# Keys written already turned out of their product, and the rotary key turned once and spread over the heads

## The edit

The columns of the key and value weights are put in another order while they are split, all keys first, then all values. The keys' product is then made with the weights as the stationary side, so that it comes out with the key's dimensions on the partitions, two heads to 128 rows; it is copied to `kT`. The rotary key is scaled by GpSimd into `krx`, turned by two transposes ahead of the query product, copied by VectorE for the first pair of heads and spread by GpSimd over the other three pairs. Even heads have rows 0 to 95 (64 plain, 32 rotary), odd heads 128 rows (32 of zeros, 32 rotary, 64 plain), and the queries are laid out to match. In the loop only the queries are turned and copied (256 columns). VectorE's split of chunk 7, the second half of the y weights, now stands ahead of its copies of keys and values.

```diff
+        kT = sb("kT", [P, 2, N_HEADS // 2, SEQ])
+        qcat = xn[:, :, 0:N_HEADS * P].rearrange("p b (h d) -> p b h d", h=N_HEADS)
+        q_pairs = xn[:, :, 0:N_HEADS * P].rearrange("p b (h d) -> p b h d", h=N_HEADS // 2)
+        krx = gg[:, 0, :].rearrange("p (b d) -> p b d", b=NB)
+        def keys_first(t):
+            return t.rearrange("p (h w d) -> p w h d", h=N_HEADS, w=2)
+        def in_two(t):
+            return t.rearrange("p (w h d) -> p w h d", h=N_HEADS, w=2)
+        def head_rows(h):
+            return P if h % 2 else QK
...
 # GpSimd
+                pool.memset(krx[:, :, 0:QK_ROPE], 0.0)
                 pool.wait_ge(rope_key_ready, l + 1)
                 for b in range(NB):
-                    ins = pool.tensor_scalar(kcat[:, b, :, QK_NOPE:], kr[:, b, :].unsqueeze(1).to_broadcast([P, N_HEADS, QK_ROPE]),
+                    ins = pool.tensor_scalar(krx[:, b, QK_ROPE:3 * QK_ROPE].rearrange("p (k d) -> p k d", k=2),
+                                             kr[:, b, :].unsqueeze(1).to_broadcast([P, 2, QK_ROPE]),
                                              rstd[:, b:b + 1], None, ALU.mult)
+                ins.then_inc(rope_key_scaled, 1)
+                pool.wait_ge(rope_key_copied, l + 1)
+                for rows_at, odd in ((slice(0, 64), 1), (slice(64, 96), 0)):
+                    ins = pool.tensor_copy(kT[rows_at, odd, 1:, :],
+                                           kT[rows_at, odd, 0, :].unsqueeze(1).to_broadcast([rows_at.stop - rows_at.start, N_HEADS // 2 - 1, SEQ]))
                 ins.then_inc(rope_key_spread, 1)
...
 # ScalarE
-                for b in range(NB):
-                    src = bk[4 + b][:].rearrange("p (h d) -> p h d", h=4)
-                    act.activation(kcat[:, b, 4:8, 0:QK_NOPE], src[:, :, 0:QK_NOPE], ACT.Copy)
-                    ins = act.activation(vv[:, b, 4:8, :], src[:, :, QK_NOPE:], ACT.Copy)
-                ins.then_inc(high_heads_copied, 1)
+                for odd in range(2):
+                    half = slice(64 * odd, 64 * odd + 64)
+                    act.activation(kT[half, odd, 2:4, :], bk[3][half, :].rearrange("p (t n) -> p t n", t=2), ACT.Copy)
+                act.activation(vv[:, 1, :, :], bk[5][:].rearrange("p (h d) -> p h d", h=N_HEADS), ACT.Copy).then_inc(high_heads_copied, 1)
...
 # VectorE
-                lo(first, 5, KVL // P * w_ukv.shape[2])
+                dve.wait_ge(hi_made, first + 6)
+                dve.tensor_tensor(in_two(w_lo[:, s, 0:KV]), keys_first(raw[:, raw_slot(first, 5), 0:KV]),
+                                  in_two(w_hi[:, s, 0:KV]).bitcast(F32), ALU.subtract).then_inc(lo_made, 1)
+                dve.wait_ge(rope_key_turned, l + 1)
+                dve.tensor_copy(kT[0:64, 1, 0, :], bk[3][0:64, SEQ:])
+                dve.tensor_copy(kT[64:96, 0, 0, :], bk[3][64:96, SEQ:]).then_inc(rope_key_copied, 1)
...
+                lo(first, 7)
                 dve.wait_ge(used, first + 6)
-                for b in range(NB):
-                    src = bk[2 + b][:].rearrange("p (h d) -> p h d", h=4)
-                    dve.tensor_copy(kcat[:, b, 0:4, 0:QK_NOPE], src[:, :, 0:QK_NOPE])
-                    ins = dve.tensor_copy(vv[:, b, 0:4, :], src[:, :, QK_NOPE:])
-                ins.then_inc(low_heads_copied, 1)
-                lo(first, 7)
+                for odd in range(2):
+                    half = slice(64 * odd, 64 * odd + 64)
+                    dve.tensor_copy(kT[half, odd, 0:2, :], bk[2][half, :].rearrange("p (t n) -> p t n", t=2))
+                dve.tensor_copy(vv[:, 0, :, :], bk[4][:].rearrange("p (h d) -> p h d", h=N_HEADS)).then_inc(low_heads_copied, 1)
...
-                    dve.tensor_copy(qkT[:, h % 2, :], bk[h % 2][0:QK, :]).then_inc(qk_copied, 1)
+                    n = head_rows(h)
+                    dve.tensor_copy(qT[0:n, h % 2, :], bk[h % 2][0:n, 0:SEQ]).then_inc(qk_copied, 1)
...
 # TensorE
-                pe.wait_ge(rope_key_ready, l + 1)
+                pe.wait_ge(rope_key_scaled, l + 1)
+                for b in range(NB):
+                    ins = pe.transpose(bk[3][0:QK, SEQ + b * P:SEQ + (b + 1) * P], krx[:, b, 0:QK], ident[:])
+                ins.then_inc(rope_key_turned, 1)
...
+                pe.wait_ge(rope_key_copied, l + 1)
-                for j in range(2):
-                    for b in range(NB):
-                        m = slice(b * P, (b + 1) * P)
-                        n = slice(j * 512, (j + 1) * 512)
-                        ins = three(bk[2 + 2 * j + b][:], c_hi[:, QT, m], c_lo[:, QT, m], w_hi[:, s, n], w_lo[:, s, n],
-                                    start=True, stop=True)
+                for t in range(N_HEADS // 2):
+                    m = slice(t * P, (t + 1) * P)
+                    three(bk[2 + t // 2][:, (t % 2) * SEQ:(t % 2 + 1) * SEQ], w_hi[:, s, m], w_lo[:, s, m],
+                          c_hi[:, QT, :], c_lo[:, QT, :], start=True, stop=True)
+                for b in range(NB):
+                    m = slice(b * P, (b + 1) * P)
+                    ins = three(bk[4 + b][:], c_hi[:, QT, m], c_lo[:, QT, m], w_hi[:, s, KV:2 * KV], w_lo[:, s, KV:2 * KV],
+                                start=True, stop=True)
...
+                    d = slice(QK_NOPE, QK_NOPE + P) if h % 2 else slice(0, QK)
                     for b in range(NB):
-                        pe.transpose(bk[h % 2][0:QK, b * P:(b + 1) * P], qcat[:, b, h, :], ident[:])
-                    for b in range(NB):
-                        ins = pe.transpose(bk[h % 2][0:QK, SEQ + b * P:SEQ + (b + 1) * P], kcat[:, b, h, :], ident[:])
+                        ins = pe.transpose(bk[h % 2][0:head_rows(h), b * P:(b + 1) * P], q_pairs[:, b, h // 2, d], ident[:])
```

More of the change, by code:

```diff
@@ L126, in trunk @@
         ts = sb("ts", [P, LT, SEQ])
-        kcat = sb("kcat", [P, NB, N_HEADS, QK])
+        kT = sb("kT", [P, 2, N_HEADS // 2, SEQ])
         vv = sb("vv", [P, NB, N_HEADS, V_HEAD])
         cn = tr[:, 0:CT, :].rearrange("p t n -> p (t n)").rearrange("p (b n) -> p b n", b=NB)
-        qcat = xn[:, :, 0:N_HEADS * QK].rearrange("p b (h d) -> p b h d", h=N_HEADS)
+        qcat = xn[:, :, 0:N_HEADS * P].rearrange("p b (h d) -> p b h d", h=N_HEADS)
+        q_pairs = xn[:, :, 0:N_HEADS * P].rearrange("p b (h d) -> p b h d", h=N_HEADS // 2)
+        krx = gg[:, 0, :].rearrange("p (b d) -> p b d", b=NB)
         def heads_out(g, b):
-            c = N_HEADS * QK if g == 0 else 0
+            c = 512 if g == 0 else 0
             return xn[:, b, c:c + 4 * V_HEAD]
-        qkT = sb("qkT", [QK, 2, 2 * SEQ])
+        qT = sb("qT", [P, 2, SEQ])
         pr = sb("pr", [P, 2, 3 * P])
@@ L265, in trunk @@
         rope_key_ready = sem("rope_key_ready")
+        rope_key_scaled = sem("rope_key_scaled")
+        rope_key_turned = sem("rope_key_turned")
+        rope_key_copied = sem("rope_key_copied")
         rope_key_spread = sem("rope_key_spread")
@@ L856, in _ @@
                 ins.then_inc(latents_hi_made, 1)
-                hi(first, 5, KVL // P * w_ukv.shape[2])
+                KV = 2 * N_HEADS * V_HEAD
+                act.wait_ge(landed[raw_slot(first, 5)], 32 * raw_turn(first, 5))
+                act.wait_ge(used, first + 5 - SPLIT + 1)
+                act.activation(in_two(w_hi[:, split_slot(first, 5), 0:KV]), keys_first(raw[:, raw_slot(first, 5), 0:KV]),
+                               ACT.Copy).then_inc(hi_made, 1)
                 hi(first, 6)
@@ L862, in _ @@
                 for j in range(2):
-                    ins = act.activation(qcat[:, 1, 4 * j:4 * j + 4, :],
+                    ins = act.activation(qcat[:, 1, 4 * j:4 * j + 4, 0:QK],
                                          bk[6 + j][:, 0:4 * QK].rearrange("p (h d) -> p h d", h=4), ACT.Copy)
@@ L1103, in rope @@
                 step(ins)
+                if heads > 1:
+                    ra, rb = (r.rearrange("p (h k) d -> p h k d", k=2) for r in (ra, rb))
+                    dve.tensor_tensor(dst[:, :, :, 0:HALF], ra[:, :, :, 0:HALF], rb[:, :, :, HALF:], ALU.subtract)
+                    return dve.tensor_tensor(dst[:, :, :, HALF:], ra[:, :, :, HALF:], rb[:, :, :, 0:HALF], ALU.add)
                 dve.tensor_tensor(dst[:, :, 0:HALF], ra[:, :, 0:HALF], rb[:, :, HALF:], ALU.subtract)
@@ L1173, in _ @@
                 ins.then_inc(latents_lo_made, 1)
-                lo(first, 5, KVL // P * w_ukv.shape[2])
+                KV = 2 * N_HEADS * V_HEAD
+                s = split_slot(first, 5)
+                dve.wait_ge(hi_made, first + 6)
[4 more added lines that the diff above has]
+                dve.tensor_copy(kT[64:96, 0, 0, :], bk[3][64:96, SEQ:]).then_inc(rope_key_copied, 1)
                 def conv(j):
@@ L1203, in _ @@
                 for j in range(2):
-                    ins = dve.tensor_copy(qcat[:, 0, 4 * j:4 * j + 4, :],
+                    ins = dve.tensor_copy(qcat[:, 0, 4 * j:4 * j + 4, 0:QK],
                                           bk[j][:, 0:4 * QK].rearrange("p (h d) -> p h d", h=4))
@@ L1208, in _ @@
```

(21 more changed lines are left out.)

## The program it belongs to

```python
q = (rmsnorm(c_q, q_norm[l]) @ w_uq[l]).reshape(B, S, N_HEADS, QK_NOPE + QK_ROPE)     # 8 heads x (64 + 32)
kv = (rmsnorm(c_kv, kv_norm[l]) @ w_ukv[l]).reshape(B, S, N_HEADS, QK_NOPE + V_HEAD)  # 8 heads x (64 + 64)
q_nope, q_rope = q[..., :QK_NOPE], apply_rope(q[..., QK_NOPE:], cos[:, :, None, :], sin[:, :, None, :])
k_nope, v = kv[..., :QK_NOPE], kv[..., QK_NOPE:]
k_rope = apply_rope(k_rope, cos, sin)          # one rotary key, shared by the heads
s = (q_nope . k_nope + q_rope . k_rope) * scale, causal mask, softmax, times v
x = x + jnp.concatenate([lru_out, attn_out], axis=-1) @ w_out[l]
```

## The kernel as it stood

| | |
|---|---|
| median of 3 runs | 901.92 us (900.42 to 902.73) |
| profiled execution, its own time | 901.65 us |
| its span | 899.9 us |
| TensorE busy | 871.4 us (97%) |
| VectorE busy | 699.6 us (78%) |
| ScalarE busy | 575.0 us (64%) |
| GpSimd busy | 101.2 us (11%) |
| chain that ended last | PE 86%, DVE 7%, ACT 3%, issue 2%, POOL 1%, DMA 1% |

### Profiler output for the unedited kernel

One profiled execution on the slowest core, in us unless ns is written; L12 is line 12 of the kernel. 1 busy time (PEld: TensorE's weight loads), 2 busy tenths in 40 slices (PEclk: granted clock), 3 DMA queues, 4 the chain that ended last, 5 costly groups with the idle time before them and its releaser, 6 DMA issues.

```text
span 899.9 us, 12922 instructions
## 1 busy us (share of the span) xinstructions
PE 871.4 (97%) x4434; PEld 732.2 (81%) x4434; DVE 699.6 (78%) x771; ACT 575.0 (64%) x633; POOL 101.2 (11%) x142
## 2 busy tenths in 40 slices
PE   6998999999999999989999999999999999999995
PEld 6987888888887997778888888888888888888883
DVE  5897665544555697778988989889888898898996
ACT  6556553444444548467777777777777777777772
POOL 2233010000000406239100000000000000000301
PEclk9999999999999999989999999999999999999999
DMA  9608485555553442529999999999999999999991
GB/s 322 248 1 292 141 298 201 178 187 201 177 175 130 159 160 94 171 91 335 361 356 367 366 372 376 356 369 376 363 368 369 368 373 360 372 376 359 378 326 47
DMA packets 176814, 245.67 MB, mean 273 GB/s; under 512 B 10134, under 2 KB 149500, under 8 KB 176780
## 3 DMA queue, kind: packets, MB, share of 16 engines
q1 hardware_dynamic: 174156, 236.23, 76.9%
q0 software_dynamic: 1472, 5.28, 1.7%
q10 hardware_dynamic: 1152, 3.71, 1.1%
HBM read 238.37 MB, written 6.82 MB: 272 GB/s over the span
## 4 chain that ended last, share of the span: by engine, by line
PE 86%; DVE 7%; ACT 3%; issue 2%; POOL 1%; DMA 1%; DVEq 0%; POOLq 0%; SPq 0%; ACTq 0%
PE bank L1496 27%; PE bank L1498 26%; PE bank L1497 26%; DVE w_lo L1061 3%; PE bank L1892 2%; PE bank L1561 1%; ACT w_hi L784 1%; DMA raw<-in_w_in 1%; ACT pr L917 1%; PE bank L1519 1%; PE bank L1587 0%; PE bank L1741 0%; PE bank L1767 0%; ACT act_hi L806 0%; DVE pT L1247 0%
## 5 line engine op out<-in xcount | busy, mean ns | idle before, releaser
L1061 DVE TENSOR_TENSOR w_lo<-raw,w_hi 128x2048 fp32r<-128x2048 f32 (+3 forms) x224 | 508.6, 2279 | 107.2 <-ACT w_hi L784 106.9
L784 ACT ACTIVATE w_hi<-raw 128x2048 fp32r<-128x2048 f32 (+3 forms) x224 | 425.1, 1902 | 96.7 <-PE bank L1498 96.7
L1496 PE MATMUL bank<-w_hi,act_lo 128*128 128x512 f32 (+1 forms) x720 | 283.8, 394 | 5.9 <-DVE act_lo L1076 2.3
L1498 PE MATMUL bank<-w_hi,act_hi 128*128 128x512 f32 (+1 forms) x720 | 280.5, 390 | 0.0
L1497 PE MATMUL bank<-w_lo,act_hi 128*128 128x512 f32 (+1 forms) x720 | 279.6, 388 | 0.0
L1496 PEld LDWEIGHTS bank<-w_hi,act_lo 128*128 128x128 f32 x720 | 135.8, 189 | 36.0 <-issue 7.7
L1498 PEld LDWEIGHTS bank<-w_hi,act_hi 128*128 128x128 f32 x720 | 135.6, 188 | 27.5
L1497 PEld LDWEIGHTS bank<-w_lo,act_hi 128*128 128x128 f32 x720 | 135.8, 189 | 25.8
L1496 PE MATMUL bank<-w_hi,sm_lo 128*128 128x512 f32 (+1 forms) x336 | 135.7, 404 | 0.2 <-DVE sm_lo L545 0.2
L1498 PE MATMUL bank<-w_hi,sm_hi 128*128 128x512 f32 (+1 forms) x336 | 130.8, 389 | 0.0
L1497 PE MATMUL bank<-w_lo,sm_hi 128*128 128x512 f32 (+1 forms) x336 | 129.9, 387 | 0.0
(11 more groups left out here) (251 smaller groups left out, 782.9 us busy)
## 6 DMA issues: line engine op xcount, KB each, us to landing
raw<-in_expert_w_gate SPq DMA_DIRECT2D x112, 512.0 KB, 6.2
raw<-in_expert_w_up SPq DMA_DIRECT2D x112, 512.0 KB, 7.4
raw<-in_expert_w_down SPq DMA_DIRECT2D x112, 512.0 KB, 6.4
raw<-in_dense_w_gate SPq DMA_DIRECT2D x22, 512.0 KB, 3.8
raw<-in_dense_w_up SPq DMA_DIRECT2D x22, 512.0 KB, 4.8
raw<-in_dense_w_down SPq DMA_DIRECT2D x22, 512.0 KB, 4.4
raw<-in_w_in SPq DMA_DIRECT2D x16, 512.0 KB, 5.5
raw<-in_w_out SPq DMA_DIRECT2D x16, 512.0 KB, 4.6
```

What stands on the lines that cost most here:

```text
L784: act.activation(w_hi[:, split_slot(first, c), 0:width], raw[:, raw_slot(first, c), 0:width], ACT.Copy).then_inc(hi_made, 1)
L1061: dve.tensor_tensor(w_lo[:, s, 0:width], raw[:, raw_slot(first, c), 0:width], w_hi[:, s, 0:width].bitcast(F32), ALU.subtract).then_inc(lo_ ...
L1496: pe.matmul(o, a_l, b_h, start=start, stop=False, **k)
L1498: return pe.matmul(o, a_h, b_h, start=False, stop=stop, **k)
```

## Measured

Run time stayed within half a per cent, up by 0.20%.

The changed kernel took 902.77 us, the median of 16 runs (900.33 to 903.75), against 900.24 us for the kernel before in the 16 runs beside it (898.12 to 902.88). The ratio is 1.0020, with a 95% interval of 1.0011 to 1.0029: 0.2% slower, about 1.8 us (the means of the two sets lie 1.8 us apart, the medians 2.5). The number lies in the predicted range, but the direction was wrong: a small gain was forecast.

The account below looks back on a forecast made before the run. TensorE sets the pace until head 0, then VectorE and ScalarE are nearly full. Per layer +1.6 us wait, -0.7 us transposes, -1.6 us copies partly hidden: about -0.5 us, -1 us in all; 900.9 us, range 897 to 904.5.

Parts of the forecast that it names:

- TensorE wait 1.6 us at head 0: At the attention loop's start: VectorE's key and value copies end about 49.1 us, so TensorE waits some 1.6 us a layer.
- 0.7 us of transposes in its first rounds: First rounds of the attention loop: fewer TensorE transposes per head, a gain of 0.7 us a layer.
- shorter VectorE copies of the six later heads: In the attention loop: 256-column copies for 512 save 0.27 us a head, 1.6 us a layer, partly hidden by ScalarE.
- the giving back: In the attention loop: savings in transposes and VectorE copies outweigh TensorE's wait, net about -0.5 us a layer.
- the rotary key's copies: Ahead of the loop on VectorE: two copies of 0.34 us wait for TensorE and push the rest back some 1.1 us.
- The copies of keys and values: Ahead of the loop on VectorE: three 512-wide copies (3 x 0.60) for four 256-wide (4 x 0.34), plus 0.45 us.
- hiding only 0.2 us a layer: In the loop: ScalarE, 97% busy at 65 to 75 us, hides a part of the later heads' 1.6 us saving.
- The split's place: Ahead of head 0: key and value copies now stand behind VectorE's 2.28 us split, ending about 49.1 us.
- The rival with the clock: Both layers: TensorE's new wait lowers its granted clock for longer, giving 905.5 us; slower by over 0.3% had chance 0.18.
- The rival's other half: In the attention loop: the gain stays hidden behind ScalarE; with the lower clock 905.5 us, slower by over 0.3% 0.18.

## Afterwards

### Why the prediction was wrong

The prediction was 900.9 us, a gain of about 1 us; measured was a loss of 0.2% (ratio 1.0020, 1.0011 to 1.0029, about 1.8 us). Per layer it had TensorE wait 1.6 us at head 0 of the attention loop and had the loop give back 2.1 us: 0.7 us of transposes in its first rounds, and 1.4 us of the shorter VectorE copies of the six later heads. The wait came as forecast; the step that failed is the giving back.

**What sets the outcome.** In each layer VectorE reaches head 0 of the attention loop 1.75 us later than before (20.29 against 18.54 us after its copy of the row scale), and the loop gives back only half of it: head 6's exponentials are still 0.83 us late in both layers. The first scan behind the loop is about 0.85 us late in layer 0 and 0.5 us in layer 1, where the kernel before is held up by another 0.35 us ahead of the scan, for a reason that isn't known. That is some 1.3 us. With the two copies of the rotary key moved from VectorE to ScalarE, and nothing else changed, the kernel took 901.89 us and the ratio was 1.0001 (0.9986 to 1.0016), against 1.0021 (1.0009 to 1.0033) for the changed kernel on the same chip; in layer 1 head 0 and the scan came 0.6 us earlier. So VectorE's extra work and wait ahead of the loop is the main cause.

**The start of the loop: the mechanism was right, one term too small.** That the rotary key's copies would push VectorE back by 1.1 us was right (1.11 us in layer 1), and so was TensorE's wait (1.49 us against 1.6). The copies of keys and values were put at 3 x 0.60 us and took 3 x 0.69, so they added 0.75 and not 0.45 us to the 4 x 0.33 us before. A copy that begins at another partition than the one ahead of it did not overlap with it: 64-row copies of 512 columns started 0.69 us apart, while in the kernel before the next operation started 0.60 us after a 512-wide copy. The Trainium skill (VectorE: DVE Perf Modes, Two Vector instructions with no wait between them) states as a model that an instruction whose input or output starts in another group of 32 partitions than that of the last instruction that read or wrote the same memory is held until all earlier ones have finished. These copies agree with it, as do the rotary key's (0.43 us apart for 256 columns, instead of 0.34).

**The loop's saving: the step that failed.** The transposes were to bring 0.7 us in the first rounds; from VectorE's copy of head 0 (1.75 us late) to the exponentials of head 2 (1.31 us late) 0.44 us came back, transposes and copies together. The six later copies were to bring 1.4 us, 1.6 less a part hidden behind ScalarE; from head 2 to head 6 the lateness fell from 1.31 to 0.83 us, by 0.48 us, and that in two places only: ahead of head 3 (0.26 us) and ahead of head 5 (0.22 us). Three things took the rest.

- ScalarE fills whole intervals. From head 1 to 2 (3.06 us in both kernels), from head 3 to 4 (3.72 us) and from head 5 to 6 (1.82 us) it works without a pause on its exponentials and on the gates and splits laid between them. The profile before said so: ScalarE was busy 97% at 65 to 75 us, and the prediction named it but charged it with hiding only 0.2 us a layer. Between heads 4 and 5 the interval shrank from 2.76 to 2.54 us, and then ScalarE and VectorE were level: with ScalarE's 1.05 us tanh taken out of it, ScalarE idled 0.85 us for VectorE, and head 5 came no earlier.
- VectorE waits for TensorE. Behind its shorter copies of heads 2 and 5 it now waits 0.23 us for TensorE's scores, where it had no such wait before.
- VectorE's split of weights at head 3 runs beside GpSimd's products. It takes 3.33 us instead of 3.06 and ends 4.04 us after GpSimd's start, as it did before (4.05), so the 0.27 us of the shorter copy ahead of it is lost.

When VectorE was given 1.33 us of copies more at heads 3 to 6, head 6 and the scan came 0.35 us later and the ratio was 1.0025 (1.0012 to 1.0039) instead of 1.0021: three quarters of VectorE's time there is not on the path.

**The split's place mattered little.** The prediction made TensorE's new wait out of the key copies standing behind VectorE's 2.28 us split of the second half of the y weights. With the split put back behind them TensorE turned head 0 without a wait and then idled 1.24 us for the split; the scan came 0.2 us earlier a layer. That kernel's ratio was 1.0001 (0.9988 to 1.0015), but its runs had a higher mean clock (0.9907 against 0.9893). At equal clock it lies 0.6 us below the changed kernel, with a standard error of 0.25 us, by the straight line told next.

**The rival with the clock was wrong in its cause.** The prediction's strongest case for a loss was that TensorE's new wait lowers the granted clock for longer. In two traces each, the clock fell in two of four loops of the kernel before and in one of four loops of the changed one, and there some 24 us after the new wait. One fall to half clock (1.2 GHz) costs 1.1 us in the loop (57.38 against 56.24 us for the same kernel and layer) and is why single traces mislead: the changed kernel's first span was the shorter one, 899.1 against 899.9 us. A straight line of time over mean granted clock, with one slope for all kernels (0.45 us per 0.001), puts the changed kernel 1.2 us above the kernel before at equal clock (standard error 0.17 us) and the one with the key copies on ScalarE 0.2 us below it (0.23). The rival's other half, that the loop's gain stays hidden, was right.

So the 1.3 us of the two loops account for the loss at equal clock; what is left of the 1.8 us lies within the interval of the measurement, 1.0 to 2.6 us. It is not in the dense part (223.2 us from layer 0's first scan to layer 1's row scale copy in all four traces of the two kernels). The part from layer 1's scan to the end took 533.2 and 534.6 us in two executions of the same changed kernel, which is too much spread to read it from.

### What to carry to other kernels

An engine with idle time right ahead of a loop is not free: work that waits there for another engine (0.85 us of idle became a 1.1 us delay) pushes everything behind it in its program order, so put such copies on the engine that idles longer, and look at what its successors then collide with. A saving inside a loop is worth only the intervals in which that engine ends the chain; take the starts of one operation per round, and if ScalarE's instructions fill the interval without a gap, count nothing for VectorE there. Look too at what stands right behind the shortened work: a split beside GpSimd ended at the same time however early it started. For such small differences compare runs at equal mean clock as well, as one kernel's ratio of 1.0001 was largely a better clock. For differences below half a per cent compare starts from a common mark within a stage in executions with the same granted clock, and not spans.

### What the runs showed of the hardware that was not expected

- A copy or other operation of VectorE whose rows start at another partition than those of the copy ahead of it started only after that copy's full duration, 0.69 us for 512 columns and 0.43 to 0.46 us for 256, instead of 0.60 and 0.34 us.
- An operation of VectorE with two SBUF inputs is slowed beside a GpSimd operation: from 1.21 to 2.89 us for 128x1020, with 1.8 us of overlap, and from 2.29 to 2.91 us for 128x2048, with GpSimd beside it all the time; GpSimd's own copy went from 1.68 to 3.65 us. In the loop the 128x2048 split took 3.00 to 3.33 us, and its end, not its length, was fixed: 4.04 to 4.05 us after GpSimd's start in three kernels.
- The same kernel on the same data has its granted clock fall to half in one loop and not in the other, from execution to execution, and the runs spread by 3.4 us (900.33 to 903.75) with it: of all 28 runs those at a mean clock of 0.995 or more took 900.3 to 901.0 us, those at 0.990 903.1 us in the median.
